# A streaming encoder layer on eight cores: work ahead of the MLP in another order, and the squares of relu on VectorE

## What was changed

The lists of the four engines and SyncE are reordered from the second prefix tile to the start of the MLP, one spill moves in chunk 0, and GpSimd's loop of squares goes.

- TensorE: `stat_p(3)` goes behind `gates(2)`, `xr_p(3)` behind `turn(0)`, `xr_h(i)` ahead of the last prefix tile; `glu_h(3)` ahead of the first `ln_tiles`; `ln_tiles` in fours; `xr_h(3)` ahead of `stat_h(4)`; `rms_c0` in one piece ahead of `turn(4)`.
- ScalarE: `square_h(0)` and `rstd_h(0)` ahead of two folds; `square_h(1)` and `square_h(3)` ahead of gelu; `exp_a` ahead of `rstd_h`; silu and squares of half 0 alternate with the tanh of tile 4; `rstd_k(0)` ahead of the last turn copies.
- VectorE: `norm_h(0)` ahead of four folds; `build_wph` one by one between the `glu`; `square_a` ahead of `xr_h`; `gate_b` and `scan` of a tile behind the next `norm_h`, ahead of and between the `glu`; `vc_cast` in fours; `y_conv(0)` block by block between the `vc_cast`; all 160 squares of relu.
- SyncE: four of the weight loads wait for prefix tile 2; `load_xh(2)` and `load_xh(3)` go behind the first spill of xr; `load_xr(0)` a tile earlier; in chunk 0 `spill_y(1)` ahead of `load_wd(1)` and `load_wd(2)`.

```diff
@@ TensorE
                 if i == 0:
                     stat_h(0)
-                    stat_p(3)
-                    xr_p(3)
                     e.wait_ge(a_wb, 4)
                     e.wait_ge(v_wb, 4)
                     e.wait_ge(v_tw, 1)
                 glu_h(i)
                 gates(r)
+                if i == 0:
+                    stat_p(3)
                 gate_h(i)
                 turn(i)
+                if i == 0:
+                    xr_p(3)
                 stat_h(i + 1)
+                xr_h(i)
                 if i == 0:
                     stat_p(4)
                     xr_p(4)
-                xr_h(i)
             conv4(5)
             dwconv(0, range(0, 4))
-            ln_tiles(0, [0, 1])
             glu_h(3)
+            ln_tiles(0, range(0, 4))
             gates(5)
-            ln_tiles(0, [2, 3])
             dwconv(0, range(4, 8))
-            ln_tiles(0, [4, 5])
             gate_h(3)
+            ln_tiles(0, range(4, 8))
             turn(3)
-            ln_tiles(0, [6, 7])
             dwconv(0, range(8, 12))
+            xr_h(3)
+            ln_tiles(0, range(8, 12))
             stat_h(4)
-            ln_tiles(0, [8, 9])
-            xr_h(3)
-            ln_tiles(0, [10, 11])
             dwconv(0, range(12, 16))
...
             gate_h(4)
-            rms_c0([0, 1])
+            rms_c0()
             turn(4)
-            rms_c0([2, 3])
@@ ScalarE
+                if r == 1:
+                    tables(SET_LN)
+                    square_h(0)
+                    rstd_h(0)
                 fold_wb(r)
                 fold_wb(4 + r)
...
-            tables(SET_LN)
-            square_h(0)
-            rstd_h(0)
-            rstd_p(3)
...
                     gate_tanh(r, j)
+                if i != 1:
+                    square_h(i + 1)
                 for j in range(4):
                     gelu(i, j)
-                for k in range(2):
-                    turn_copy(i, k)
-                square_h(i + 1)
+                if i == 0:
+                    tables(SET_LN)
+                    rstd_p(3)
+                turn_copy(i, 0)
+                turn_copy(i, 1)
+                if i == 1:
+                    square_h(i + 1)
                 tables(SET_LN)
+                for j in range(4):
+                    exp_a(r, j)
                 rstd_h(i + 1)
                 if i == 0:
                     rstd_p(4)
-                for j in range(4):
-                    exp_a(r, j)
                 sqrt_m(r)
...
-            glu_tanh(4, 1)
             rstd_c(0)
             tables(SET_SILU)
-            glu_tanh(4, 2)
-            for g in range(0, 4):
-                silu(0, g)
-            glu_tanh(4, 3)
-            square_yc0(0)
-            for b in range(1, 4):
+            for b in range(4):
+                if b < 3:
+                    glu_tanh(4, b + 1)
                 for g in range(4 * b, 4 * b + 4):
                     silu(0, g)
                 square_yc0(b)
@@ VectorE
-                if r == 1:
-                    fold_wb(2)
-                    fold_wb(6)
+            norm_h(0)
+            for i in (2, 6, 3, 7):
+                fold_wb(i)
             square_p(3)
-            norm_h(0)
-            fold_wb(3)
-            fold_wb(7)
-            xr_p(3)
             for i in range(3):
                 r = i + EARLY
                 if i > 0:
+                    gate_b(r - 1, 0)
+                    scan(r - 1, 0)
                     for j in range(4):
                         conv_cast(r, j)
                     tail_x(r)
-                for j in range(4):
+                glu(i, 0)
+                if i > 0:
+                    gate_b(r - 1, 1)
+                    scan(r - 1, 2)
+                for j in range(1, 4):
                     glu(i, j)
+                    build_wph(4 * i + j - 1, 4 * i + j)
                 gate_u(r)
+                build_wph(4 * i + 3, 4 * i + 4)
                 turn_copy(i, 2)
                 turn_copy(i, 3)
+                square_a(r, 0)
+                square_a(r, 1)
                 if i == 0:
+                    xr_p(3)
                     square_p(4)
-                    xr_p(4)
                 xr_h(i)
                 norm_h(i + 1)
-                for h in range(2):
-                    square_a(r, h)
-                for h in range(2):
-                    gate_b(r, h)
-                    scan(r, 2 * h)
-                build_wph(6 * i, min(6 * i + 6, 16))
+                if i == 0:
+                    xr_p(4)
+            gate_b(4, 0)
+            scan(4, 0)
...
             xr_h(3)
             norm_h(4)
-            for g in range(12, 14):
-                vc_cast(0, g)
             gate_b(5, 0)
-            for g in range(14, 16):
+            gate_b(5, 1)
+            for g in range(12, 16):
                 vc_cast(0, g)
             glu(4, 0)
-            gate_b(5, 1)
-            glu(4, 1)
             ln_var(0)
-            ln_sub(0, 0)
-            glu(4, 2)
-            ln_norm(0, 0)
-            glu(4, 3)
-            ln_sub(0, 1)
-            ln_norm(0, 1)
+            for b in range(4):
+                ln_sub(0, b)
+                ln_norm(0, b)
+                if b < 3:
+                    glu(4, b + 1)
             xr_h(4)
...
             scan(5, 2)
+            y_rnn(0)
             turn_copy(4, 2)
             turn_copy(4, 3)
-            y_rnn(0)
             for b in range(4):
                 y_conv(0, b)
-            for g in range(16):
-                vc_cast(1, g)
+                for g in range(4 * b, 4 * b + 4):
+                    vc_cast(1, g)
...
-                    if f % 4 != 3:
-                        e.wait_ge(a_relu, F + 1)
-                        e.tensor_tensor(out=hT[:, f, :n], in0=bank_of("up", F)[:, :n], in1=t_relu[F % 3][:, :n], op=ALU.mult).then_inc(v_h2, 1)
+                    e.wait_ge(a_relu, F + 1)
+                    e.tensor_tensor(out=hT[:, f, :n], in0=bank_of("up", F)[:, :n], in1=t_relu[F % 3][:, :n], op=ALU.mult).then_inc(v_h2, 1)
@@ GpSimd: the loop of L1551 to L1559 goes
@@ SyncE
             load_xh(0)
+            e.wait_ge(d_xp[0], 16)
             for i in (2, 6, 3, 7):
                 load_wb(i)
...
                     load_xh(1)
-                    e.wait_ge(p_xrp, 4 * NP)
-                    e.wait_ge(v_sqp, NP)
-                    load_xh(2)
-                if i == 1:
-                    e.wait_ge(v_hn, 8)
-                    load_xh(3)
-                if i == 2:
-                    load_xr(0)
...
                 spill(gg_d, gg, i, d_sgg)
+                if i == 1:
+                    load_xr(0)
...
                 spill(xr_d, xrs, i, d_sxr)
+                if i == 0:
+                    e.wait_ge(p_xrp, 4 * NP)
+                    e.wait_ge(v_sqp, NP)
+                    load_xh(2)
+                    e.wait_ge(v_hn, 8)
+                    load_xh(3)
...
                     if g == 4 and c == 0:
+                        spill_y(1)
                         e.wait_ge(d_sgg, 16 * NM)
-                        e.wait_ge(v_yc, 32)
                         load_wd(1)
                         load_wd(2)
-                        spill_y(1)
```

More of the change, by code:

```diff
@@ L499, in ln_tiles, with rms_c0 @@
                     e.matmul(ps[7][:, :n], lhsT=onesP[:], rhs=ring_v(S, 1, g % 4), start=(g == 0), stop=(g == 15)).then_inc(p_lt, 1)
-            def rms_c0(bs):
+            def rms_c0():
                 n = SUP[0][1]
                 e.wait_ge(a_mean, 1)
-                for b in bs:
+                for b in range(4):
                     e.wait_ge(a_syc, b + 1)
@@ L965, in _ @@
                 gelu(3, j)
+            tables(SET_LN)
             turn_copy(3, 0)
             turn_copy(3, 1)
+            for j in range(4):
+                exp_a(5, j)
             for g in range(8, 12):
                 dw_evac(0, g)
-            tables(SET_LN)
-            for j in range(4):
-                exp_a(5, j)
             square_h4(0)
@@ L998, in _ @@
                 gelu(4, j)
+            rstd_k(0)
             turn_copy(4, 0)
@@ L1550, in _ @@
             cast_wu(3)
-            for c in range(NM):
-                n = MCH[c][1]
-                more = c + 1 < NM
-                if c > 0:
-                    e.wait_ge(p_dn, 8 * c)
-                for f in range(3, 32, 4):
-                    F = 32 * c + f
-                    e.wait_ge(a_relu, F + 1)
-                    e.tensor_tensor(out=hT[:, f, :n], in0=t_relu[F % 3][:, :n], in1=t_relu[F % 3][:, :n], op=ALU.mult).then_inc(g_h2, 1)
         @block.sync
```

52 lines of the change are left out of this document (24 added, 28 removed).

## The computation

```python
hn = rmsnorm(x) ; xr, gate, glu_v, glu_g = split(hn @ w_in)        # 512 columns each
xr_c = causal_conv4(xr)                                            # depthwise, 4 taps
r, i = sigmoid(blockdiag(xr_c, w_r)), sigmoid(blockdiag(xr_c, w_i))
a = exp(-8 * r * softplus(-lam)) ; b = sqrt(1 - a*a) * i * xr_c
h_t = a_t * h_(t-1) + b_t                                          # scan over time
y_rnn = h * gelu(gate)
vc = causal_conv31(glu_v * sigmoid(glu_g))                         # depthwise, 31 taps
y_conv = silu(layernorm(vc))
x = x + concat(rmsnorm(y_rnn), rmsnorm(y_conv)) @ w_out
x = x + square(relu(rmsnorm(x) @ w_up)) @ w_down                   # 4096 wide
```

## Baseline

| | |
|---|---|
| Times of three runs | 984.75, 979.0, 989.31 us; median 984.75 |
| The profiled execution | 981.9 us; span of its slowest core, 4: 980.4 us |
| Spans of the eight cores | 962.8 (core 6) to 980.4 us |
| Busy in the span | TensorE 840.6 us (86%), VectorE 479.6 (49%), ScalarE 430.4 (44%), GpSimd 63.0 (6%) |
| Chain that ended last | TensorE 66%, VectorE 11%, ScalarE 7%, DMA 6% |

### One profiled run, no edit

One profiled execution on the slowest core, in us unless ns is written; L12 is line 12 of the kernel. 1 busy time (PEld: TensorE's weight loads), 2 busy tenths in 40 slices (PEclk: granted clock), 3 DMA queues, 4 the chain that ended last, 5 costly groups with the idle time before them and its releaser, 6 DMA issues.

```text
span 980.4 us, 13720 instructions; the slowest of 8 cores (962.8 to 980.4 us)
## 1 busy us (share of the span) xinstructions
PE 840.6 (86%) x4580; PEld 453.5 (46%) x4580; DVE 479.6 (49%) x764; ACT 430.4 (44%) x670; POOL 63.0 (6%) x67
## 2 busy tenths in 40 slices
PE   1965986867696957899699999999999999999995
PEld 0432443434363436455355555555555554555552
DVE  6468257474523564657432565136742457224213
ACT  2685534535254675486332553137330572323201
POOL 0000000000000000012000120001200111001100
PEclk9977988989797987999799999999999999999998
DMA  8887457838453586967935587346944478356151
GB/s 238 171 212 148 61 105 185 122 86 114 125 73 102 116 178 140 243 212 173 243 126 180 175 239 263 129 137 197 265 176 172 155 203 258 145 186 200 46 200 72
DMA packets 64418, 161.03 MB, mean 164 GB/s; under 512 B 15968, under 2 KB 49248, under 8 KB 52064
## 3 DMA queue, kind: packets, MB, share of 16 engines
q1 hardware_dynamic: 56688, 137.66, 45.8%
q0 software_dynamic: 7664, 22.51, 15.7%
HBM read 161.00 MB, written 34.25 MB: 199 GB/s over the span
## 4 chain that ended last, share of the span: by engine, by line
PE 66%; DVE 11%; ACT 7%; DMA 6%; issue 5%; SPq 3%; DVEq 0%; ACTq 0%; POOLq 0%
PE ps L655 21%; PE ps L636 17%; PE ps L410 10%; PE ps L532 5%; PE ps L388 3%; DMA xall<-xT 3%; PE ps L467 2%; DVE ti L1148 2%; DMA r<-w_in_a 2%; DMA yc_spill<-xall 1%; PE ps L447 1%; DVE r L1132 1%; PE ps L428 1%; ACT xall L715 1%; DVE hn L1231 1%
## 5 line engine op out<-in xcount | busy, mean ns | idle before, releaser
L655 PE MATMUL ps<-r 128*128 128x428 bf16 (+1 forms) x1280 | 233.9, 342 | 6.0 <-DVE r L1463 6.0
L636 PE MATMUL ps<-hn,r 128*128 128x428 bf16 (+1 forms) x1280 | 235.4, 343 | 2.6 <-ACT hn L863 2.5
L655 PEld LDWEIGHTS ps<-r 128*128 128x128 bf16 x1280 | 124.2, 97 | 113.0 <-issue 8.8
L636 PEld LDWEIGHTS ps<-hn,r 128*128 128x128 bf16 x1280 | 125.0, 98 | 108.1 <-issue 6.0
L1027 ACT ACTIVATE r<-ps 128x428 f32<-128x428 f32 (+1 forms) x160 | 81.8, 521 | 126.5 <-PE ps L636 107.9
L1463 DVE TENSOR_TENSOR r<-ps,r 128x428 bf16<-128x428 f32 (+1 forms) x120 | 70.8, 596 | 100.1 <-ACT r L1027 100.0
L410 PE MATMUL ps<-hn,r 128*128 128x428 bf16 (+2 forms) x480 | 96.9, 358 | 18.0 <-DVE r L1219 15.3
L1559 POOL TENSOR_TENSOR r<-r 128x428 bf16<-128x428 f32 (+1 forms) x40 | 48.6, 1215 | 483.4 <-ACT r L1027 483.4
L410 PEld LDWEIGHTS ps<-hn,r 128*128 128x128 bf16 x480 | 48.3, 102 | 62.6 <-issue 27.6
L388 PE MATMUL ps<-xall,onesM 128*128 128x428 bf16 (+3 forms) x112 | 33.8, 466 | 47.4 <-DVE xall L1078 18.5
L1312 DVE TENSOR_TENSOR ps<-ps,rsH 128x428 f32<-128x428 f32 (+1 forms) x24 | 14.6, 607 | 93.7 <-PE ps L655 93.7
(11 more groups left out here) (136 smaller groups left out, 872.2 us busy)
## 6 DMA issues: line engine op xcount, KB each, us to landing
r<-wdn_b SPq DMA_DIRECT2D x40, 1024.0 KB, 6.0
r<-wup_b SPq DMA_DIRECT2D x36, 1024.0 KB, 6.3
xall<-xT SPq DMA_DIRECT2D x8, 1712.0 KB, 15.4
wdn_b<-w_dn POOLq DMA_DIRECT2D x8, 1024.0 KB, 11.1
r<-w_in_b SPq DMA_DIRECT2D x8, 768.0 KB, 25.6
yT<-xall SPq DMA_DIRECT2D x3, 1712.0 KB, 12.8
wup_b<-w_up POOLq DMA_DIRECT2D x4, 1024.0 KB, 13.1
r<-w_up POOLq DMA_DIRECT2D x4, 1024.0 KB, 16.5
```

The source lines that it names most:

```text
L636: ins = e.matmul(b[:, :n], lhsT=wu[U % 4][:, k, mi * 128:(mi + 1) * 128], rhs=hn[:, k, :n], start=(k == 0), stop=(k == 7))
L655: ins = e.matmul(b[:, :n], lhsT=wd[(U + 2) % 3][:, k, :], rhs=hT[:, k, :n], start=(k == 0), stop=(k == 31))
```

## Forecast, written ahead of the run

Ahead of the MLP no engine is full and order decides; the MLP is bound by matmuls. Stage terms sum to -71.0 us, 6 is given back: 981.9 - 65 = 917 us, range 898 to 946.

## On the chip

The edit saved 6.2% of the run time.

The kernel after takes 923.3 us (median of four executions, 919.4 to 923.7) against 981.9 us for the kernel before beside it: a ratio of 0.9385, 95% interval 0.932 to 0.945. Forecast were 917 us, 898 to 946. The profiled execution took 922.95 us; its slowest core, 7, has a span of 921.1 us. Now and then an execution runs some per cent longer, with cores at a lower granted clock; the times and ratios here leave those out.

What follows compares the result with a forecast made beforehand.

Steps and rivals of the forecast that it cites:

- allowance of 6: Given back from the sum for near ties of two engines in five places and a hand-laid schedule: 6 us.
- Tiles 1, 2 and 3 and the second depthwise: TensorE's waits there go or shrink under the new queues: -10.4, -13.1, -20.9 and -8.1 us.
- Tile 0: From conv4(2), 68.1 us: glu_h(0) after 23.8, about 12 of it without TensorE work; 70.1 in all, +2.0.
- Tile 4: 41.6 us, set by ScalarE, idle 8.2 before silu; its new line takes 31.1, -10.5.
- Chunk 0: MLP's first chunk, 101.4 us: last yc spill ahead of two 1 MB loads, -8.0; ends 0 and -9.1.
- Other transfers: Moved loads load_xh(2), load_xh(3) and load_xr(0) on SyncE, and GpSimd's kept weight casts: counted 0.
- rival (b): From 139.5 to 389.8 us, DMA ceiling 0.82 costs +4, with chunk 0 unimproved +12: 929 us; chance 0.08.
- Squares of relu: 40 squares go from GpSimd to VectorE in the MLP, covered except at chunk ends; ends -0.6 and +1.2 a chunk, taken 0.
- Start: To 71.4 us: four weight loads held until prefix tile 2 lands remove VectorE's 2.00 us wait, -2.0.
- (a): Tiles 1 to 3: waits move, conv_cast and glu(i,0) standing behind a gate_b that waits for ScalarE's sqrt; 941 us; chance 0.11.
- (c): Before glu_h(0) in tile 0: late fold loads cost from 90 us on, slower than before from 155; chance 0.03.
- (d): Order changes but another engine keeps the stages at their length, time within 1%; chance 0.02.

Runs made afterwards that it cites:

- the last kernel: Kernel after with four w_down tiles cast in chunk 0, two w_up early, other casts spread, rms_c0 in parts, prefix tile in the hole: 909.0 us, ratio 0.928.

## Afterwards

### Why the prediction was right or wrong

The time was right within the range, 923.3 for 917; the sum of its terms was 71 us, and 58.6 came. That it came so near is in part luck: two terms were 13.8 us short, and what made up for them were stages that came 5.5 us better than forecast and an allowance of 6 given for other reasons. Point by point, after the stage table:

- **Tiles 1, 2 and 3 and the second depthwise** came 0.5 to 1.8 us better than forecast each. The reasons given hold where they were run alone: the `build_wph` and TensorE's order in tile 3 give 15.6 and 19.1 us on the kernel before. For the rest of tiles 1 to 3 and for the second depthwise the waits named are gone or small, and no run has those edits alone.
- **Tile 0** cost 3.9, not 2.0. The line to `glu_h(0)` was right (24.1 us, forecast 23.8); what stands behind it took 47.6 against my 46.3, and the mean over the cores before is 67.7, not core 4's 68.1. What I did not say is that the hole was avoidable: with the prefix tile in it the stage takes 61.4.
- **Tile 4**, term -10.5, came to -3.5. The step that failed is "four blocks of silu and square at 3.5": it lets ScalarE run on, but the square of block 2 needs a ring buffer that `rms_c0` of block 0 gives back, and the change had put that in one piece behind `gate_h(4)`. The wait stood in the code (`square_yc0`: b > 1 waits for p_rcb), and I priced TensorE's half of it only. With the order mended the stage takes 32.6; I had 31.1.
- **Chunk 0**, term -8.0, came to -1.2. The order of the spill is worth 5 to 7, near what was meant. What I left out is that a front shorter by 58 us brings transfers closer to chunk 0: DMA there went from 0.82 to 1.02 busy (cores 4 and 7), up tiles wait for weights and on core 7 `stat_m(0)` still waits 3.4 us. That this is all that chunk 0 lost is not shown: early casts give 3.2 us of it back. The bound that I gave for this ("DMA is busy 0.82 there and the last byte may land no earlier") was the right one, and I took the other end.
- **Other transfers, counted 0**, with rival (b) at 0.08: the weakest step. Its ceiling of 0.82 was wrong, for the DMA reached 0.98 to 0.99 in tiles 1 and 2; its kind was right. The average over the stretch hid it: by the earlier trace rows tile 1 alone had 0.82 of 48.6 us, 39.9 us of DMA time, and was forecast to last 38.2. In the first profile no core was caught by a late spill in tiles 1 to 3; in the second profile of the same kernel one was, for 7 us, and in runs with other edits cores lost up to 20. With `rms_c0` in parts, with the prefix tile in the hole and with both, what the engines saved was lost to transfers again, until bytes were taken out.
- **Squares of relu, 0**: measured at most about 1 us gained in all, inside the ends. By the Trainium skill's rule (SBUF — State Buffer, section Who interferes with whom) a pair of scans would have lost a whole square, 0.9 us; it lost 0.46 to 0.60, so the exclusion that the rule tells of is seen here in part of each square.
- **Start**, term -2.0, came to -0.6. The 2.00 us that VectorE waited for prefix tile 2 stood on core 4 alone; on none of the other seven cores did it wait there. In the profile after, core 1 waits 2.22 us and core 3 0.26. So the term was read from a chance of one core; before, the stage's length differed between cores by 7 us.
- **The allowance of 6** stood for near ties of engines. Of the five places named, two cost something on core 7: `vc_cast(0,12)` 2.9 us, and the last gate spill, for which ScalarE waited 4.5. Most of what the sum lacked came from tile 4 and chunk 0, which were not among the five.
- **Rivals (a), (c), (d)** did not happen: `conv_cast` holds TensorE 2.3 us, the hole ahead of `glu_h(0)` is 12.8, and the stages moved.

### What to carry to other kernels

Shortening a stretch by ordering its engines raises the DMA share of that stretch by the same factor: before counting a saving, divide its DMA time by the new length, stage by stage and not on the average of several, and look for what lands last if the quotient comes near 1. There an edit to the order of transfers can help (the spill of `yc`, 5 to 7 us) or hurt (`load_xh(3)` sent later), but what kept the engines' savings here was taking bytes out of the stretch. Read each term from several cores, as a wait on the slowest one can be that core's alone. And where a list of one engine is made of blocks that share a ring, check for each block who gives its buffer back and where that stands in the other engine's list.

### What the runs showed of the hardware

- A megabyte written by a cast from f32 took twice the DMA time of one that SyncE moved: 63.8% for 5.70 MB against 33.9% for 6.44 in the same 78 us. And GpSimd's casts landed in 13 to 21 us in that stretch while SyncE's transfers took 15 to 41 on core 7; on core 2 of the run with `rms_c0` in parts one took 53. The queue with the larger packets (5.70 MB in 792 against 6.44 in 4658) fared better; why is not shown.
- With DMA at 0.95 to 0.99 from 140 to 240 us in the one that was traced, five executions of the kernel after lie between 920 and 933 us on one chip; five of the last kernel, with 0.59 to 0.69 there, between 908.1 and 909.9 on another. A full DMA can show as scatter of the slowest core. It need not: with the prefix tile in the hole the DMA was 0.86 to 0.94 busy there, the xr spill of tile 1 took 43.7 to 51.4 us on all eight cores, and five executions lie between 922.3 and 925.6.
- In chunk 0 core 7 took 83.2 us from up(0) to out(1) at a granted clock of 0.94, core 0 of the same execution 75.4 at 1.00: the core that waited longer for transfers had a lower clock on top.
